# GpSimd's right sides and masked beta made one head ahead in a DeltaNet and pooling block

## The edit

Head one's right sides and masked beta are made at the step level1a of head zero instead of level2a. Those of heads two and three, which stood at level2a of heads one and two, are made at level6a (right sides) and level6c (masked beta) of heads zero and one. As the right sides overwrite a buffer that TensorE reads twice, a wait for the second reader is added.

```diff
@@ right_sides
                 if h:
                     pool_.wait_ge(S["decay_mm"], h)
+                    pool_.wait_ge(S["decay_win_mm"], h)
@@ GpSimd's walk over the steps
                 for s, (step, _) in enumerate(STEPS):
                     slabs_to(splits_wanted(h, s))
                     if h + 1 < HEADS:
-                        if step == "level2a":
-                            right_sides(h + 1)
-                            masked_beta(h + 1)
+                        if step == "level1a" and not h:
+                            right_sides(1)
+                            masked_beta(1)
+                        elif step == "level6a" and h + 2 < HEADS:
+                            right_sides(h + 2)
+                        elif step == "level6c" and h + 2 < HEADS:
+                            masked_beta(h + 2)
                         elif step == "decay_win":
                             decays(h + 1)
```

## What the kernel has to compute

```python
G = jnp.cumsum(g, axis=-1)                    # per head, chunks of 64
diff = G[..., :, None] - G[..., None, :]
gamma = jnp.exp(jnp.where(incl, diff, -jnp.inf))
kk = jnp.einsum('bhnid,bhnjd->bhnij', k, k)
a_mat = jnp.where(strict, kk * beta[..., :, None] * gamma, 0.0) + jnp.eye(CHUNK, dtype=q.dtype)
eg = jnp.exp(G)
rhs = jnp.concatenate([v * beta[..., None], k * (beta * eg)[..., None]], axis=-1)
sol = lax.linalg.triangular_solve(a_mat, rhs, left_side=True, lower=True, unit_diagonal=True)
u, w = sol[..., :d_v], sol[..., d_v:]
...
v_new = u_c - jnp.einsum('bhck,bhkv->bhcv', w_c, S)
```

## Where the time went without the edit

| | before |
|---|---|
| three runs | 405.75, 420.59, 420.77 us |
| profiled execution: its time, its span | 406.43 us, 404.6 us (core 2; the eight cores 398.4 to 404.6) |
| busy share: PE, DVE, ACT, POOL | 89%, 61%, 45%, 39% |
| GpSimd's right sides and masked beta of head one | 79.82 to 89.7 us |
| the same of head two | 134.85 to 144.38 us |
| the same of head three | 164.13 to 172.5 us |
| TensorE idle before the sums of squares of k at 93.05, 144.05 and 196.71 us | 3.68, 2.16 us, under 1 us |

### Its profile

How to read it: one execution, slowest core, us unless ns; L and a number is a source line. 1 busy time by engine, 2 the same in 40 slices (tenths; PEclk the granted TensorE clock), 3 DMA queues, 4 the chain that set the end, 5 groups by cost and what they waited for, 6 DMA issues and landing times.

```text
span 404.6 us, 8867 instructions; the slowest of 8 cores (398.4 to 404.6 us)
## 1 busy us (share of the span) xinstructions
PE 359.4 (89%) x3618; PEld 304.5 (75%) x3618; DVE 247.8 (61%) x540; ACT 180.6 (45%) x321; POOL 157.4 (39%) x184
## 2 busy tenths in 40 slices
PE   0699999788999978899979989999799999999992
PEld 0456867655888757697678978989799999999991
DVE  5899898793865949858597464243644333333343
ACT  1794267215535155342642524502644444444443
POOL 9308456580620926900032330000254444444440
PEclk9999999996999989999999999999989999999999
DMA  7931100100650002100033130799869999999101
GB/s 189 337 144 54 53 2 0 54 2 0 193 226 2 2 2 105 53 2 2 2 105 105 55 105 4 214 322 345 322 218 301 316 322 326 316 305 328 61 2 52
DMA packets 13032, 56.12 MB, mean 139 GB/s; under 512 B 1728, under 2 KB 3008, under 8 KB 9920
## 3 DMA queue, kind: packets, MB, share of 16 engines
q1 hardware_dynamic: 12704, 55.40, 41.1%
q10 hardware_dynamic: 288, 0.16, 0.3%
HBM read 55.03 MB, written 0.52 MB: 137 GB/s over the span
## 4 chain that ended last, share of the span: by engine, by line
PE 59%; DVE 21%; DMA 6%; issue 6%; ACT 5%; POOL 2%; SPq 0%; DVEq 0%; POOLq 0%
PE ps L1826 18%; PE ps L1516 12%; DVE kv L405 4%; DMA big<-in_xT 3%; PE ps L1533 3%; DMA big<-in_w_out 3%; PE ps L1380 3%; DVE rstd_row L1004 3%; PE ps L1632 2%; PE ps L1382 2%; PE ps L1381 2%; PE ps L1420 2%; PE ps L1592 1%; DVE small L1157 1%; PE ps L1571 1%
## 5 line engine op out<-in xcount | busy, mean ns | idle before, releaser
L644 POOL TENSOR_TENSOR slab_lo<-ring,slab_hi 128x1024 fp32r<-128x1024 f32 x22 | 51.9, 2360 | 101.0 <-ACT slab_hi L916 101.0
L1826 PEld LDWEIGHTS ps<-kv,ring 128*128 128x128 f32 x672 | 79.9, 193 | 1.9
L1826 PE MATMUL ps<-kv,ring 128*128 128x130 f32 x672 | 80.1, 278 | 0.0
L1345 DVE SCALAR_TENSOR_TENSOR raw<-ps,cols,raw 128x128 f32<-128x128 f32 x84 | 29.4, 351 | 53.2 <-ACT raw L927 51.7
L1516 PE MATMUL ps<-xw_hi,slab_hi 128*128 128x512 f32 (+1 forms) x120 | 49.2, 410 | 0.0
L1516 PE MATMUL ps<-xw_lo,slab_hi 128*128 128x512 f32 (+1 forms) x120 | 48.8, 406 | 0.0
L1516 PE MATMUL ps<-xw_hi,slab_lo 128*128 128x512 f32 (+1 forms) x120 | 47.4, 395 | 0.0
L544 POOL TENSOR_TENSOR gam<-gam,beta_m 128x256 f32<-128x256 f32 x16 | 12.8, 830 | 63.7 <-ACT gam L749 63.7
L405 DVE SCALAR_TENSOR_TENSOR kv<-raw,cols,kv 128x1023 f32<-128x1023 f32 (+2 forms) x24 | 36.1, 1505 | 0.3
L927 ACT ACTIVATE raw<-ps,cols 128x128 f32<-128x128 f32 x42 | 19.1, 457 | 34.0 <-PE ps L1826 34.0
L510 POOL TENSOR_TENSOR slab_lo<-stage,slab_hi 128x256 fp32r<-128x256 f32 x24 | 19.3, 835 | 22.0 <-ACT slab_hi L660 21.6
(11 more groups left out here) (306 smaller groups left out, 737.6 us busy)
## 6 DMA issues: line engine op xcount, KB each, us to landing
ring<-in_w_up SPq DMA_DIRECT2D x22, 1024.0 KB, 7.7
ring<-in_w_down SPq DMA_DIRECT2D x22, 512.0 KB, 8.6
stage<-in_w_in SPq DMA_DIRECT2D x20, 512.0 KB, 3.9
big<-in_xT SPq DMA_DIRECT2D x8, 512.0 KB, 12.9
big<-in_w_out SPq DMA_DIRECT2D x1, 2560.0 KB, 14.8
big<-in_w_out SPq DMA_DIRECT2D x1, 1536.0 KB, 10.5
xwn<-in_xT SPq DMA_DIRECT2D x1, 520.0 KB, 5.8
inverse<-in_final_norm_w SPq DMA_DIRECT2D x1, 512.0 KB, 23.7
```

What stands on the lines that cost most here:

```text
L644: pool_.tensor_tensor(down_lo[:, g % 2, :], ring_down(g), down_hi[:, g % 2, :].bitcast(F32), ALU.subtract)\
L1345: dve.scalar_tensor_tensor(y, up[:, LEAD - tap:WIN - tap], cols[:, c + LEAD - tap:c + LEAD - tap + 1], y, ALU.mult, ALU.add)\
L1826: last = pe.matmul(bank(up_bank(g, e))[:, 0:WIN], ring_up(g)[:, e, k, :], h2[:, k, :] if g else x2_w[k], start=(k == 0), stop=(k == KT - 1))
```

## On the chip

Run time went up by 2.0%.

| | before | after |
|---|---|---|
| median of ten timed runs | 419.53 us (405.4 to 420.77) | 414.37 us (413.26 to 415.95) |
| ratio of the compared runs | | 1.0205, 95% interval 1.0182 to 1.0228 |
| profiled execution: its time, its span | 406.43 us, 404.6 us | 412.62 us, 410.8 us |
| busy share: PE, DVE, ACT, POOL | 89%, 61%, 45%, 39% | 91%, 60%, 44%, 38% |
| GpSimd's set of head one | 79.82 to 89.7 us | 70.26 to 77.56 us |

A forecast was written before the change was run, and what follows sets the result against it. The heads were taken as bound by a chain between TensorE and VectorE, stretched by GpSimd; 1.9 + 1.4 + 1.0 - 0.8 = 3.5 us off 405.75 us gave 402.3 us, predicted as 402.5 us, range 400.0 to 405.6 us.

The forecast's parts named there:

- the rival: Strongest slower case: stretched work at 114 to 124 us delays the products u and w, clock drop stays; about 408 us.
- the short one at 144 us: Low clock behind TensorE's 2.2 us wait before head two's sums: 4 us at 0.64, costing 1.4 us, would go.
- whenever GpSimd works beside it: In the heads, VectorE's work is stretched by GpSimd: taps take 1.80 us, two 4.04 us, against 1.28 us alone.
- Head two's set: Set moved to about 114 to 124 us: 1.9 us off taps and small operations, 1.4 us off low clock.
- Head one's set: Set moved 7 us forward: two taps lose 1.5 us, small operations near 77 us gain about 0.5; 1.0 us net.
- four terms of the sum: In the heads: 1.9 + 1.4 + 1.0 - 0.8 = 3.5 us saved.
- The price at 114 us: Next head's five small operations and one tap stretched about 3 us, mostly hidden by TensorE's dense work; 0.8 us stays.

## Review

### Why the prediction was wrong

**The main cause of the measured outcome.** The ratio of 1.0205 is a granted TensorE clock of 0.81 in the MLP, on at least one pair of neighbouring cores in every execution of the kernel after. The one trace kept of them shows it from 295 us to the end; the others have the same mean clock on the hit cores, 0.931 to 0.946. Hit cores took 411.3 us in the mean, the others of the same executions 395.8 us, and the slowest core is the time. The executions of before that they were held against took 405.4 to 406.0 us, and the profiled one (406.43 us) had no such pair, with cores at 398.4 to 404.6 us. Run again unchanged on another chip in a later session, the kernel after had such a pair in one execution of seven and took 400.11 us against 405.82 us, a ratio of 0.9868 (0.9832 to 0.9904). The change itself saves about 5 us in the mean of the cores; the first comparison laid another event of 15.6 us over it. The long executions show it too: the seven of before took 418.7 to 420.8 us, those of after 413.3 to 416.0 us.

**The step that failed.** The forecast summed what the change would save in the heads (3.5 us) and took it off 405.75 us, "the lowest run of before and the one that the profiled execution (406.43 us) agrees with". That takes the MLP at full clock on every core for granted, and this term, put at nothing without a reason, was 15.6 us in the mean of the hit cores. Two of the three runs of before, 420.59 and 420.77 us, lay 15 us higher, and nothing of that went into the sum, the range or the rival; the one clock drop that was priced was the short one at 144 us. The time of 414.37 us lies outside the forecast range of 400.0 to 405.6 us; the 400.11 us of the later session lies in it, by its lower end, since the heads saved 5.3 us in the mean of the cores (400.8 to 395.5 us) and not 3.5 us.

**What sets the 0.81 off** was narrowed down, not settled. With TensorE's pause ahead of the MLP stretched from 2.50 to 4.42 us all eight cores had it in all ten executions, six with the new order and four with the old. With the same pause and zeros as operands of the MLP, on a third chip, none of seven executions had it. So it answers to the numbers that the MLP multiplies when it comes back after a pause, and it does not need the new order; that the link is the current which they draw was not measured. A loose end is the kernel of before with zeros and its plain pause: two of its ten executions had cores at mean clocks of 0.831 to 0.923, and no trace shows where. The Trainium skill, "TensorE: Matmul & The Clock Gate", Part 1, tells of a peak-current limiter that takes a die to 13/16 of the clock some 5 to 20 us after a third core of it starts dense matmuls, and that zero operands do not trip. The traces agree on the ratio (0.81), on the zeros and on the delay (12.5 us behind the end of the 2.50 us pause on core 4). They differ on who is hit: here it was pairs, cores 4 and 5 at 0.81 beside cores 6 and 7 of the same die at 1.00, and in both traces of before all eight cores ran at 1.00 from 302 us to the MLP's end. Why all 14 listed executions after were hit in the first comparison, where before by its times had seven of ten, and one of seven in the later session, where before had three of 23, is open; the chip is an untested rival, as it differed between the later sessions and is not on record for the first. That the change makes the event more frequent was not shown, nor that it does not.

**GpSimd's set of right sides and masked beta stretches VectorE's convolution taps.** Right, but not "whenever GpSimd works beside it", as the forecast put it. Two taps fell from 4.04 to 2.60 us, two others from 1.80 to 1.28 us each, and a run that made the sets a second time at the old place lost the whole gain (406.45 us). The Trainium skill, "SBUF — State Buffer", section "Who interferes with whom", says that a VectorE instruction with two SBUF inputs contends with a GpSimd instruction that reads SBUF. The trace agrees: the tap reads two tiles of SBUF and was stretched, while scaling a PSUM bank (128x512) took 0.68 us with GpSimd busy or idle.

**Head two's set: 1.9 us of chain and 1.4 us of clock.** The forecast gave 3.3 us to making head two's set early. That was too large for the mean core. Moving the sets of heads two and three alone gave 1.4 us on the cores, with the price below in it, so about 2.1 us before it. The 1.4 us of clock were read off core 2, the only core of that trace with a drop at 144 us; in a second trace of the kernel before five of eight cores had one there.

**Head one's set: 1.0 us.** Of the four terms of the sum this is the one mis-sized most. Making head one's set early was worth 3.9 us (399.5 us on the cores with the set at its old place, 395.5 us with it moved). The sums of squares came 2.0 us sooner, and the decays behind them 3.8 us sooner (94.1 us for 97.9 us in the mean of the cores, two traces of each kernel): TensorE's wait fell from 1.81 to 3.68 us, by the core, to 0.43 us, and with it went the half clock behind it, which 15 of 16 cores in two traces of before had somewhere between 88 and 100 us. That clock is the 1.8 us between the two leads. The forecast priced that clock for head two and not for head one, where the trace that it was made from showed it on every core.

**The price at 114 us: 0.8 us.** The forecast charged this for the next head's first small operations and a tap, which now run beside GpSimd. Right in size. The lead of 3.8 us at the decays is 3.1 us at the products u and w (114.2 us for 117.3 us), so 0.7 us were given back while three of the small operations took 0.70 to 1.02 us instead of 0.25 to 0.29 us and the tap 2.06 us instead of 1.28 us, some 2.5 us of stretch in all where about 3 us was forecast.

### What to carry to other kernels

Read the granted clock of every core in every execution before a ratio is believed: here a neighbour pair at 0.81 was worth three times the change and of the other sign. Where the times of a kernel fall in two groups, put the second group into the forecast as a case of its own with its time. A wait of TensorE can cost itself and the half clock behind it, so price both, core by core: behind waits of 1.81 to 3.68 us 15 of 16 cores had the half clock, behind later ones of 2.15 us six of 16; and a helper engine's work that shares the path of VectorE's two-input operations is best put where VectorE waits anyway.

### What the runs showed of the hardware that was not expected

- A clock of 0.81 for 100 us and more on pairs of neighbouring cores, with 521 matmuls in 80 us instead of 613; a hit core was 15.6 us longer in the mean.
- 1.9 us more of TensorE's pause ahead of a dense stretch took that event from some executions to all (ten of ten, eight cores of eight), at a cost of about 20 us of device time over the plain kernel's executions without it, and with the same pause and zero operands it was absent (none of seven, on another chip).
- Some executions were hit harder than any that was traced: 439.2 us with cores at a mean clock of 0.831, 436.6 us and 432.08 us, in three different kernels. No trace shows where those clocks fell.
